# Relu of every second MLP slice on ScalarE instead of VectorE, in a four-layer hybrid decoder trunk

## The diff under test

For odd slices the relu is an activation on ScalarE, which reads the PSUM bank and writes the bf16 slice of `hid`; it stands in ScalarE's queue at the place of the "hid" stage. VectorE waits for it with a new semaphore and does the product as before, from the bf16 relu and the bank. Even slices are unchanged.

```diff
--- before.py
+++ after.py
@@ -300,7 +300,7 @@
 
         a_lruc, a_sq, a_kv, a_q, a_sel = sig("a_lruc"), sig("a_sq"), sig("a_kv"), sig("a_q"), sig("a_sel")
         a_rg, a_glu, a_bcx, a_exp, a_gn, a_lru = sig("a_rg"), sig("a_glu"), sig("a_bcx"), sig("a_exp"), sig("a_gn"), sig("a_lru")
-        a_wo, a_y, a_r, a_att = sig("a_wo"), sig("a_y"), sig("a_r"), sig("a_att")
+        a_wo, a_y, a_r, a_att, a_hid = sig("a_wo"), sig("a_y"), sig("a_r"), sig("a_att"), sig("a_hid")
 
         v_par, v_ks, v_x, v_h, v_gate = sig("v_par"), sig("v_ks"), sig("v_x"), sig("v_h"), sig("v_gate")
         v_pad, v_glu, v_cx, v_dg, v_sc, v_gn = sig("v_pad"), sig("v_glu"), sig("v_cx"), sig("v_dg"), sig("v_sc"), sig("v_gn")
@@ -735,6 +735,13 @@
                     act.wait_ge(*p_proj.at(("b", i, c)))
                     after_wout(act, i)
                     e.copy(out=YT[:, 2 + c, :], in_=psb[proj_r.of(("b", i, c))][:]).then_inc(*a_bcx.up(("b", i, c)))
+                elif kind == "hid":
+                    m, n = a
+                    if n % 2:
+                        act.wait_ge(*p_hid.at((m, n)))
+                        if m:
+                            act.wait_ge(*p_y.at((m - 1, 7, 3)))
+                        e.activation(out=hid[:, n, :], in_=psb[hid_r.of((m, n))][:], func=AF.Relu).then_inc(*a_hid.up((m, n)))
                 elif kind == "sc":
                     i, h, kt = a
                     n0 = max(kt - 4 * (i % 4), 0) * 128
@@ -1015,10 +1022,13 @@
                     m, n = a
                     ps = psb[hid_r.of((m, n))]
                     dve.wait_ge(*p_hid.at((m, n)))
-                    if m:
-                        dve.wait_ge(*p_y.at((m - 1, 7, 3)))
-                    e.tensor_scalar(out=hid[:, n, :], in0=ps[:], scalar1=0.0, scalar2=None, op0=ALU.max).then_inc(*v_hid.up(("relu", m, n)))
-                    dve.wait_ge(*v_hid.at(("relu", m, n)))
+                    if n % 2:
+                        dve.wait_ge(*a_hid.at((m, n)))
+                    else:
+                        if m:
+                            dve.wait_ge(*p_y.at((m - 1, 7, 3)))
+                        e.tensor_scalar(out=hid[:, n, :], in0=ps[:], scalar1=0.0, scalar2=None, op0=ALU.max).then_inc(*v_hid.up(("relu", m, n)))
+                        dve.wait_ge(*v_hid.at(("relu", m, n)))
                     e.tensor_tensor(out=hid[:, n, :], in0=hid[:, n, :], in1=ps[:], op=ALU.mult).then_inc(*v_hid.up((m, n)))
                 elif kind == "pv":
                     i, h, kt = a
```

## What the kernel has to compute

```python
D_MODEL = 1024; BATCH = 8; SEQ = 2048; DEPTH = 4; D_FF = 4 * D_MODEL
...
def reference(x, ...):
    for l in range(DEPTH):
        h = rms_norm(x, pre_mix_g[l])
        u = h @ w_in[l]
        u_conf, u_sc, u_att, u_lru = jnp.split(u, splits, axis=-1)
        y_a = conformer_conv_mixer(u_conf, ...)   # GLU, conv 31, group norm, swish
        y_b = short_conv_mixer(u_sc, ...)
        y_c = moba_attention(u_att)               # block-sparse causal attention, 4 heads
        y_d = rglru_mixer(u_lru, ...)             # conv 4, gates, scan over time
        y = jnp.concatenate([y_a, y_b, y_c, y_d], axis=-1) @ w_out[l]
        x = x + rms_norm(y, post_mix_g[l])
        h = rms_norm(x, pre_mlp_g[l])
        m = jnp.square(jax.nn.relu(h @ mlp_w1[l])) @ mlp_w2[l]
        x = x + rms_norm(m, post_mlp_g[l])
    return x
```

## Where the time went without the edit

| | before |
|---|---|
| time, median of 3 runs | 3336.58 us (3336.28 to 3338.07) |
| profiled execution, its time | 3335.84 us |
| span of its slowest core | 3334.2 us |
| mean granted TensorE clock, slowest core | 0.980 |
| TensorE matmul busy | 3064.5 us, 92% |
| VectorE busy | 1770.3 us, 53% |
| ScalarE busy | 1495.2 us, 45% |
| GpSimd busy | 784.6 us, 24% |
| share of the chain that ended last | TensorE 76%, issue 8%, VectorE 7%, ScalarE 7% |

### Its profile

One profiled execution on the slowest core, in us unless ns is written; L12 is line 12 of the kernel. 1 busy time (PEld: TensorE's weight loads), 2 busy tenths in 40 slices (PEclk: granted clock), 3 DMA queues, 4 the chain that ended last, 5 costly groups with the idle time before them and its releaser, 6 DMA issues.

```text
span 3334.2 us, 50444 instructions; the slowest of 8 cores (3330.3 to 3334.2 us)
## 1 busy us (share of the span) xinstructions
PE 3064.5 (92%) x14912; PEld 1396.8 (42%) x15200; DVE 1770.3 (53%) x3339; ACT 1495.2 (45%) x2547; POOL 784.6 (24%) x1484
## 2 busy tenths in 40 slices
PE   5499999999899999989999999999989999999987
PEld 2143444444343444434444344444434444444433
DVE  2455474554746455564654645555474654645462
ACT  3544453553345355363444445345443444545401
POOL 2022213122231222212222221221322222121221
PEclk9699999999999999999999999999999999999999
DMA  9288979979898998979989798996999989797886
GB/s 204 34 127 117 166 127 145 169 112 165 147 156 158 140 183 112 168 123 140 190 123 173 132 154 153 137 181 99 161 159 144 185 120 174 117 148 133 123 148 118
DMA packets 260389, 480.25 MB, mean 144 GB/s; under 512 B 34848, under 2 KB 56224, under 8 KB 259744
## 3 DMA queue, kind: packets, MB, share of 16 engines
q0 software_dynamic: 212544, 386.49, 78.5%
q10 hardware_dynamic: 17136, 67.12, 6.7%
q1 hardware_dynamic: 30448, 23.39, 2.9%
HBM read 812.02 MB, written 33.55 MB: 254 GB/s over the span
## 4 chain that ended last, share of the span: by engine, by line
PE 76%; issue 8%; DVE 7%; ACT 7%; DMA 2%; ACTq 0%; SPq 0%; DVEq 0%; POOL 0%; POOLq 0%
PE ps L430 28%; PE ps L618 26%; PE ps L607 7%; PE ps L431 4%; PE ps L531 3%; PE ps L549 2%; DVE sb_hid L1020 2%; PE ps L468 2%; ACT sb_pt L744 1%; PE ps L559 1%; DMA sb_wb<-w_in 1%; PE ps L575 1%; DVE sb_hid L1022 1%; DVE sb_R L1061 1%; DVE sb_R L1038 1%
## 5 line engine op out<-in xcount | busy, mean ns | idle before, releaser
L415 POOL DMA_DIRECT2D sb_wb<-w x1024 | 542.4, 530 | 1833.3 <-PE ps L431 1246.0
L430 PE MATMUL ps<-sb_hB,sb_wb 128*128 128x512 bf16 x3518 | 868.7, 385 | 46.1 <-DVE sb_hid L1022 40.6
L618 PE MATMUL ps<-sb_hid,sb_wb 128*128 128x512 bf16 x4020 | 892.5, 379 | 4.8 <-issue 0.2
L618 PEld LDWEIGHTS ps<-sb_hid,sb_wb 128*128 128x128 bf16 x4096 | 399.5, 98 | 479.7 <-issue 1.9
L430 PEld LDWEIGHTS ps<-sb_hB,sb_wb 128*128 128x128 bf16 x3584 | 343.6, 99 | 475.8 <-issue 106.6
L744 ACT ACTIVATE sb_pt<-ps 128x512 bf16<-128x512 f32 (+3 forms) x640 | 319.9, 529 | 424.5 <-PE ps L531 278.1
L430 PE MATMUL ps<-sb_hA,sb_wb 128*128 128x512 bf16 x1964 | 478.8, 381 | 11.4 <-DVE sb_hA L902 7.3
L843 ACT COPY sb_R<-ps 128x512 f32<-128x512 f32 x256 | 149.8, 585 | 647.2 <-PE ps L618 529.7
L1020 DVE TENSOR_SCALAR sb_hid<-ps 128x512 bf16<-128x512 f32 x512 | 351.6, 687 | 163.9 <-PE ps L431 154.4
L1022 DVE TENSOR_TENSOR sb_hid<-sb_hid,ps 128x512 bf16<-128x512 bf16 x512 | 352.3, 688 | 55.5 <-DVE sb_hid L1020 2.7
L430 PEld LDWEIGHTS ps<-sb_hA,sb_wb 128*128 128x128 bf16 x2016 | 196.8, 98 | 242.7 <-issue 16.1
(11 more groups left out here) (114 smaller groups left out, 2623.5 us busy)
## 6 DMA issues: line engine op xcount, KB each, us to landing
sb_wb<-w POOLq DMA_DIRECT2D x1024, 256.0 KB, 5.4
sb_wb<-w_in POOLq DMA_DIRECT2D x320, 256.0 KB, 5.9
sb_wb<-w_out POOLq DMA_DIRECT2D x128, 256.0 KB, 5.0
xs<-sb_x ACTq DMA_DIRECT2D x48, 512.0 KB, 11.9
sb_x<-xs ACTq DMA_DIRECT2D x48, 512.0 KB, 12.1
sb_R<-sb_gc SPq DMA_DIRECT2D x512, 33.8 KB, 8.0
out<-sb_x ACTq DMA_DIRECT2D x16, 512.0 KB, 7.8
sb_x<-x ACTq DMA_DIRECT2D x3, 2048.0 KB, 20.0
```

Of the source, the lines that this page charges most:

```text
L415: e.dma_start(out=wb[slot][:], in_=w_d[l, j]).then_inc(*d_wb[slot].up(key, 16))
L430: e.matmul(psb[bank][:], lhsT=wt[:, kc, :], rhs=h[:, kc, :], start=(kc == 0), stop=False)
L618: q = e.matmul(psb[bank][:], lhsT=wt[:, k, :], rhs=hid[:, 8 * qt + k, :], start=(qt + k == 0), stop=(qt == 3 and k == 7))
```

## Measured

Run time went up by 1.4%.

The kernel with the change takes 3382.4 us against 3337.3 us of the kernel before beside it: a ratio of 1.0136, 95% interval 1.0113 to 1.0159, so 45 us slower. The profiled execution took 3382.0 us, its span is 3380.5 us, the mean granted TensorE clock of that core 0.974.

A forecast was written before the change was run, and what follows sets the result against it. The prediction took TensorE to be held in the MLP stretch by a VectorE backlog, with ScalarE full in late mixer steps. -34 us of waits, +21 of ScalarE work and +5 of hand-over made -8: 3328 us, range 3300 to 3356.

The forecast's parts named there:

- What VectorE's relief brings: MLP stretch: 256 relus leave a backlogged VectorE; about half of 68.2 us of its waits comes back, -34 us.
- Where VectorE isn't behind: Odd slices: VectorE waits for ScalarE about as long as its relu took, so almost all 176 us is off the path.
- What ScalarE's added work costs: Eight late mixer steps, 4.5 moved relus each where ScalarE is full, delaying exps: 8 x 4.5 x 0.585 = 21 us.
- A hand-over between the engines and shifted waits: Passing relus from ScalarE to VectorE, and waits that move: a few us more, estimated at 5.
- The strongest way to the other side: Odd slices: ScalarE's bursts hold the relu, VectorE stands behind, both queues back up: about 3358 us; slower by over 0.2%: 0.30.
- The sum: Whole kernel: -34 us of waits back, 21 us of ScalarE work, 5 us of hand-over and shifted waits; net -8 us.

## Review

### Why the prediction was wrong

The forecast was 3328 us, faster by 8, from half of TensorE's waits for VectorE coming back (-34 us), ScalarE's added work in attention-heavy steps (+21 us) and 5 us for hand-overs and shifted waits. Measured were 3382.4 us, 45 us slower, outside the range of 3300 to 3356.

**The main cause is the place of the relus in ScalarE's in-order queue, above all of two a step.** The kernel works in 16 tile steps, four a layer, of which the fourth has the most attention tiles; in 15 of them the MLP's 32 slices are interleaved with the mixer's work. A moved relu waits for its slice's matmuls, and two of the 16 a step stand ahead of a group of ten gate activations whose input is ready. With that wait put into the kernel before and no work moved, the kernel is 56 us slower (ratio 1.0169), and with it at slices 3 and 19 alone, ahead of the ten gate activations, 49 us (1.0147). With the moved relus of these two slices put behind the third gate activation, and everything else as in the change, the kernel takes 3344.4 us: 38 of the 45 us are gone. The Trainium skill, "PSUM — Partial Sum Buffer", section "Engine vs sequencer instructions", says that ScalarE's, VectorE's and GpSimd's queues are strict FIFO. The trace agrees: ScalarE is idle for 1.23 us ahead of slice 3's relu, with the gates' input there. It is idle for 342.2 us ahead of all moved relus together, but most of that is idle time that it had at other places before: in all, its idle time fell from 1839 to 1754 us.

Point by point:

- *What VectorE's relief brings: half of TensorE's 68.2 us of waits for VectorE.* Right in mechanism and size. With the product of every odd slice left out and nothing given to ScalarE the kernel took 3295.2 us, 42 us faster (one execution), and 29.9 of the 68.2 us of waits were gone.
- *Where VectorE isn't behind, it waits for ScalarE about as long as its own relu took, 176 us.* Right in the main: it stood 191.7 us, in front of 164 of the 256 products, 1.2 us each against the 0.69 of its relu.
- *What ScalarE's added work costs, 21 us in the eight late steps of the layers.* The size came out, 21 us (3359.3 us, interval 15 to 27, with a relu of nearly the same length that waits for no slice), in part by luck: in the trace the four fourth steps carry 9.5 of 17.5 us, the third only 2.6, and the second, which the forecast left out, 5.
- *"A hand-over between the engines and shifted waits cost a few us more, an estimate of 5."* This is the step that failed. The relu was priced by its 0.6 us and not by the moment at which it can start, and the work that it holds back meanwhile was put at no more than these 5 us. The new wait of ScalarE's queue alone, with no work moved, costs 56 us.
- *The strongest way to the other side* saw bursts of ScalarE holding the relu and VectorE behind it, at 3358 us. Its time was nearer, but the direction was reversed: the relu holds the bursts. TensorE's waits for the slices' products fell, 40.6 to 23.8 us, so no backlog of VectorE reached it there; its waits for ScalarE grew. And ScalarE is not fuller where it was fullest: 13.98 of 15 us busy before, 13.41 in a window of the same stretch after, with TensorE at 11.64 and 11.24.
- *The sum with measured terms*: -42 + 21 + 56 = +35 us, against +45. The 10 us left are not attributed. The terms needn't add; that VectorE's relief can't be had where it waits for the relu on ScalarE is a likely reason, which no run tried.

With the relus of even slices on ScalarE in place of odd ones the kernel took 3383.1 us, the same time. There the gates are free, but the activation that feeds the gates' matmuls is held in their place, and TensorE waits 23.0 us for it; that the totals agree isn't explained. One core of that kernel lost 37 us (3333.2 to 3370.2) with its mean granted clock at 0.979 before and 0.981 after, so a loss of this size doesn't need a lower clock.

With the two worst places mended the change still isn't a gain, ratio 1.0029 (1.0004 to 1.0054), 10 us slower. The measured terms don't give this: 42 us of relief against 21 us of work and 56 - 49 = 7 us for the 14 other waits would be a gain of 14 us. The 24 us between stay open.

The Trainium skill, "Perfetto Trace Analysis", section "Optimizing Scalar/DVE Operations", says that it may make sense to offload some work to ScalarE if VectorE is saturated. VectorE's 53% before was not that on the average, and the profile shows a stretch in which it nearly was (13.17 of 15 us, in the first step of a layer). In the slice stretches of the first and second steps the version with the two relus inside the gates gained 9 us (629.6 to 620.6 us), and it gave back 16.5 us in the third and fourth (796.0 to 812.5 us).

### What to carry to other kernels

Before an operation goes to a less busy engine, look at what stands behind it in that engine's queue and when its own input arrives. ScalarE, which ran ahead of TensorE here, was doing work early that TensorE would need; a wait put in front of that work takes the lead away. Two such waits cost 49 us over 15 steps, 3.3 us a step, for relus of 0.6 us each. If the operation must go there, put it behind the ready work that is short enough to fill the time until its input comes, and test the wait alone, without the work: it is an experiment of a few lines.

### What the runs showed of the hardware

- A relu of a 128x512 fp32 bank to bf16 took 596 ns on ScalarE and 687 ns on VectorE. The Trainium skill, "ScalarE: Activation LUTs", section "Rules for kernel authors", prefers VectorE for relu, for its speed in bf16; for this form, an fp32 source in PSUM, the measurement says the opposite.
- The granted clock fell behind a short stall of TensorE. After waits of ScalarE's making, TensorE stood 2.09 us before a score tile, and behind it the matmuls of the kernel after took 0.63 us each where they had taken 0.38. TensorE in the kernel after, and its window from 1480.30 (length, busy us of TensorE matmul, weight load, VectorE, ScalarE, GpSimd, granted clock, DMA share, GB/s):

```profile
1480.03 0.38 PE L531 MATMUL ps<-sb_qaug,sb_kaug 128*128 128x512 bf16 x1 [2.09 <-ACT sb_pt L751]
1480.24 0.27 PE L549 MATMUL ps<-sb_pt,sb_vaug 128*128 128x256 bf16 x1
1480.38 2.32 PE L430 MATMUL ps<-sb_hB,sb_wb 128*128 128x512 bf16 x7
1482.50 0.63 PE L431 MATMUL ps<-sb_hB,sb_wb 128*128 128x512 bf16 x1
...
1480.30:1484.30 4.00, 4.00 (x14) 1.56 (x13) 0.96 (x2) 1.26 (x3) 0.53 (x1) 0.62 0.26 49
```

  The granted clock of that window is 0.62, most of it at the lower of the two levels, 1.2 GHz. Over the run the slowest core's mean clock fell from 0.980 to 0.974, so (1 - 0.974) x 3380.5 - (1 - 0.980) x 3334.2 = 21 us more of full-speed time were withheld, give or take 3 for the rounding of the two clocks. That bounds the share of the clock in the 46 us by which the span grew; what of it lengthened the path wasn't tried apart. The version with the two relus inside the gates has 0.976 and 3342.9 us, which is 14 us withheld in a kernel that is only 9 us longer in the span. And with even slices a core lost 37 us with no more clock withheld than before (3370.2 us at 0.981, 3333.2 us at 0.979).
